# First merge piece beside the last attention units, a V job moved forward, four slot numbers raised: a hybrid decoder block on eight cores

## The chip, the cores and the metric

One Trainium2 chip, eight cores, one program. Each core computes half of the query blocks of one of the four sequences (core 2b takes the even 256-token blocks of batch b, core 2b+1 the odd ones), so each core has 2048 own tokens and works with up to 4096 tokens of context. The metric is the device time of the slowest core in microseconds; lower is better.

## The reference, cut to what matters

```python
h = rmsnorm(x, attn_norm_g)
hq, hf, hi, hg, aq, ak, av, gl = split(h @ w_in)
y_hg = hgrn2_mix(hq, hf, hi, hg, lb, out_gain) @ w_branch_hg     # gated linear recurrence, 8 heads
y_at = moba_attention(norm(aq), norm(ak), av, rel_table) @ w_branch_attn   # own block + top 3 blocks
merged = sigmoid(gl[0]) * y_hg + sigmoid(gl[1]) * y_at
x = x + merged @ w_out
x = x + swiglu_ffn(rmsnorm(x, ffn_norm_g))
```

## The kernel before

Everything is written out by hand for the five engines, with semaphores. Four parts follow each other: one long first part (norm of x, both branches), then the merge (`pe_merge`, line 1246), the output projection and the FFN. The change touches the first part and the start of the merge.

**The first part is two streams on the same engines.** The recurrence (HGRN) is cut into 64 groups (8 heads of 8 groups of 512 tokens). Group k begins at step k; a step has 20 slots (`NSLOT`), and each operation of a group has a fixed slot number, counted from the group's first slot: `T_Z` 0 (forget projection, 8 matmuls of 512 columns over four slots), `T_Q` 7 (query projection, two slots of 4 matmuls of 256), `T_G` 10 (gate projection), `T_V` 12 (value projection, four slots), `T_KD` 21 and `T_A` 23 (transposes, scores), `T_SN` 23 (state increments), `T_UP` and `T_CA` 25 (VectorE state update line 984, POOL copies line 1097), `T_O` 28 (outputs, lines 644 and 646), `T_SQ` 29 (ScalarE square, line 785), `T_NS` 31 (sum by a matmul with ones, line 690), `T_RS` 32 (ScalarE ln and exp), `T_M1` 38 (VectorE norm, line 965), `T_OH` 40 (POOL product into `ohgT`, line 1107). So a group runs over two steps, and its second half lies beside the next group's first half. The query projection (line 675) waits for the state update of the group before (`h_S`), the outputs for POOL's copies (`h_Sb`), the sum for ScalarE's square (`h_sq`).

**The other stream is a list, `ITEMS`.** Per head: projection jobs ("k", "q", "v", `JOBS`), of which the first `NPRE` = 15 come ahead of all units, and then 72 attention units "u" (a 256-query block by a 256-key block), with five V jobs among them (`V_AFTER`: after units 8, 22, 36, 48, 62). A K or Q job is 8 matmuls (lines 479, 485), a sum of squares by a matmul with ones on bank 3 (line 494, one item later), ln and exp on ScalarE, and VectorE's norm (`knorm`, line 851, two items later). A V job is 32 matmuls of 128 columns (line 504) and a ScalarE copy (line 743). Behind the last job of those 15 stand the `gates` (line 511: 16 small matmuls with the block means, which wait for the norm of the last Q job); then VectorE selects the blocks (lines 866 to 878), TensorE transposes the masks at units 3 and 10, VectorE copies them (line 887), SP writes them to DRAM (line 1188), waits, and loads them spread over the partitions (line 1198, at most six chunks ahead); VectorE multiplies them into the exponentials (line 896, for unit 7 first, at item u9). A unit is its scores (`qk`, lines 528 to 532), ScalarE's exp (line 736), and five units later (`PVLAG`) `pv` with 4 matmuls (line 559). Unit 7's `pv` so stands at u12. For a query block that is full, VectorE divides (`evac`, lines 921, 925) and SP transposes into `attT` by DMA (line 1204).

**The order.** `item_table` spreads the items evenly by cost over 64 steps: each item has a planned cost (K and Q jobs 1.95, V 1.8, unit 0.7), each slot the planned cost of its HGRN matmuls (`H_COST`), and slot for slot every engine first issues the HGRN step and then the items up to `ITEM_AT`. All engines follow the same order and stand still at the first wait that isn't met. The items end with step 63, slot 19. After that come only the rest of the last group's slots (20 to 40), the `pv` of units 67 to 71, the masks and biases of the last two units and the last `evac`; then the merge.

**The merge** has 32 iterations (8 column tiles of 128 by 4 groups of 512 tokens), each of four pieces of 8 matmuls of 512 columns: `bh` (recurrence branch, line 1259), `ba` (attention branch, line 1263), `g0` and `g1` (the two gates from `hT`, lines 1267, 1272). It waits for all 64 `attT` transposes and the last `ohgT` product before its first matmul. ScalarE's tanh (lines 1281, 1283; the buffers `th0`, `th1` lie over the attention buffers), VectorE's products (1289, 1292) and POOL's sum (1320) follow. Weights of the first two column tiles go into buffers of the first part as those come free: `g0` of tile 0 at POOL's item u64 of head 7 (line 1079), `bh` and `ba` of tile 0 at item x = 13 of head 7, `g1` of tile 0 in slot 4 and all four of tile 1 in slots 12 and 16 of the last group (lines 1116 to 1134).

Of the kernel before, what the change touches and what calls it, by code (L numbers as in the profile page):

```python
# [33 lines left out]
T_L2 = 7  # L34
T_ZL = 7
T_SC = 10
T_Q = 7
T_G = 10
T_V = 12
T_SM = 11  # L40
# [11 lines left out]
T_SN = 23  # L52
T_UP = 25
T_CA = 25
T_O = 28
T_SQ = 29
T_NS = 31
T_RS = 32
T_M1 = 38
T_OH = 40  # L60
T_KM = 21
# [54 lines left out]
def build_program():  # L116
# [166 lines left out]
    def aT(ft):  # L283
        if ft < 8:
            return ohgT[:, ft, :]
        if ft < 16:
# [7 lines left out]


    UNITS = [(s_, n) for s_ in range(8) for n in range(2 * s_ + 2)]
    JOBS = [("k", 0), ("v", 0), ("k", 1), ("q", 0), ("k", 2), ("k", 3), ("q", 1), ("k", 4), ("k", 5), ("q", 2),
            ("k", 6), ("k", 7), ("q", 3), ("v", 1), ("v", 2), ("v", 3), ("v", 4), ("v", 5), ("v", 6), ("v", 7)]
    NPRE = 15
    V_AFTER = {8: 15, 22: 16, 36: 17, 48: 18, 62: 19}  # L300
    JOB_COST = {"k": 1.95, "q": 1.95, "v": 1.8, "u": C_U, "n": C_N}
    KQ_BEFORE = [sum(1 for kind, _ in JOBS[:x] if kind != "v") for x in range(20)]
    LAG = 3
    H_COST = [0.0] * NSLOT
# [9 lines left out]
    for h_ in range(H):  # L314
        for x_, (kind, i_) in enumerate(JOBS[:NPRE]):
            ITEMS.append((h_, kind, x_))
            while h_ == 0 and tiles < min(32 + LAG, 4 + LAG + 5 * x_ // 2 + 3):
                ITEMS.append((0, "n", tiles))
                tiles += 1
            if h_ == 0 and x_ + 1 < NPRE and JOBS[x_ + 1][0] == "k":  # L320
                assert tiles >= 4 * JOBS[x_ + 1][1] + 4 + LAG
        for u_ in range(72):
            ITEMS.append((h_, "u", u_))
            if u_ in V_AFTER:
                ITEMS.append((h_, "v", V_AFTER[u_]))
# [11 lines left out]
    def item_table():  # L337

        table, done, spent = [], 4 + LAG, 0.0
        total = sum(item_cost(i) for i in ITEMS[done:NORM_END]) + NORM_STEPS * sum(H_COST)  # L340
        for x in range(NSLOT * NORM_STEPS):
            spent += H_COST[x % NSLOT]
            while done < NORM_END and spent + 0.5 * item_cost(ITEMS[done]) <= total * (x + 1) / (NSLOT * NORM_STEPS):
                spent += item_cost(ITEMS[done])
                done += 1
            if x % NSLOT == NSLOT - 1 and x < 7 * NSLOT:
                while done < ITEMS.index((0, "n", 4 * (x // NSLOT) + 7 + LAG)) + 1:
                    spent += item_cost(ITEMS[done])
                    done += 1
            table.append(done)  # L350
        table[-1] = NORM_END
        done, spent = NORM_END, 0.0
        slots = (64 - NORM_STEPS) * NSLOT
        total = sum(item_cost(i) for i in ITEMS[NORM_END:]) + (64 - NORM_STEPS) * sum(H_COST)
        for x in range(NSLOT * (NSTEP - NORM_STEPS)):
            spent += H_COST[x % NSLOT]
            while done < len(ITEMS) and spent + 0.5 * item_cost(ITEMS[done]) <= total * (x + 1) / slots:
                spent += item_cost(ITEMS[done])
                done += 1
            if x == slots:  # L360
# [33 lines left out]
    for h_, kind, x_ in ITEMS:  # L394
        if kind == "n":
            if LAG <= x_ < NDMA + LAG:
                users.append(("n", x_ - LAG))
        elif kind == "u":
            users.append(("u", 72 * h_ + x_))
            if x_ in MASK_TR:  # L400
                users.append(("mt", 2 * h_ + MASK_TR[x_]))
        else:
            users.append((kind, 20 * h_ + x_))
            if 3 <= x_ < NPRE:
                FOUR.add(users[-1])
# [37 lines left out]
    def pe_attn(pe):  # L443
# [91 lines left out]
        def pv(h, ui):  # L535
# [25 lines left out]
            if own:  # L561
                mm.then_inc(S["a_pv"], 1)

        pe.wait_ge(S["const"], 5)
        for (h, kind, x), pend in zip(ITEMS, PEND):
            if kind == "n":
                if LAG <= x < NDMA + LAG:
                    norm_tr(x - LAG)
            elif kind == "u":
                qk(h, x)  # L570
                for u in pv_units(x):
                    pv(h, u)
                if x in MASK_TR:
                    masks(h, MASK_TR[x])
            else:
                if kind == "v":
                    v_job(h, x)
                else:
                    kq_job(h, x)
                if x == 0 and h > 0:  # L580
                    for ui in range(72 - PVLAG, 72):
                        pv(h - 1, ui)
                if x == NPRE - 1:
                    gates(h)
            if pend:
                sums(12 * pend[0] + KQ_BEFORE[pend[1]])
            yield
        for ui in range(72 - PVLAG, 72):
            pv(7, ui)


    def pe_step(pe, j, s_):
# [110 lines left out]
    def act_attn(act):  # L703
# [9 lines left out]
        for (h, kind, x), pend in zip(ITEMS, PEND):  # L713
# [13 lines left out]
            elif kind == "u":  # L727
# [7 lines left out]
                else:  # L735
                    act.activation(out=PT[u % 6][:, 0:w], in_=PS[RB[("u", u)]][:, 0:w],  # L736
                                   func=AF.Exp).then_inc(S["a_exp"], 1)
            else:
                bank = RB[(kind, 20 * h + x)]
                if kind == "v":  # L740
                    G = JOBS[x][1]
# [93 lines left out]
    def dve_attn(dve):  # L835
# [94 lines left out]
        for (h, kind, x), pend in zip(ITEMS, PEND2):  # L930
# [3 lines left out]
            elif kind == "u":  # L934
# [8 lines left out]
                    select(h)  # L943
                if x - 1 in MASK_TR:
                    mask_copy(h, MASK_TR[x - 1])
            else:
                if x == 0 and h > 0:
                    mask_mul(h - 1, 70)
# [4 lines left out]
            if pend:  # L953
                knorm(*pend)
            yield
        mask_mul(7, 70)
        bias_mul(7, 70)
        bias_mul(7, 71)
        evac(63)

    def dve_step(dve, j, s_):
        k = grp(j, s_, T_M1)
# [209 lines left out]
    def sp_main(sp):  # L1172
# [51 lines left out]
        for h, kind, x in ITEMS:  # L1224
            if kind in ("k", "q", "v"):
                if x == 1 and h > 0:
                    att_block(8 * h - 1)
                continue
            if kind == "n":
                continue  # L1230
            if x == 0 and h + 1 < H:
                sp.wait_ge(S["bt"], 2 * h + 2)
# [11 lines left out]
        att_block(63)  # L1244

    def pe_merge(pe):
        for b in range(2):
            pe.wait_ge(S[f"a_att{b}"], 512)
        pe.wait_ge(S["h_oh"], 64)
        for it in range(32):  # L1250
            ct, g = it // 4, it % 4
            p, b0 = ct % 2, 4 * (it % 2)
            cols = slice(g * 512, (g + 1) * 512)
            if it >= 2:
                pe.wait_ge(S["m_mb"], it - 1)
            if g == 0:
                pe.wait_ge(S[f"bh_in{p}"], 16 * (ct // 2 + 1))
            for kt in range(8):
                pe.matmul(PS[b0][:], W4["bh"][p][:, kt, :], ohgT[:, kt, cols], start=(kt == 0), stop=(kt == 7))  # L1259
            if g == 0:  # L1260
                pe.wait_ge(S[f"ba_in{p}"], 16 * (ct // 2 + 1))
            for kt in range(8):
                pe.matmul(PS[b0 + 1][:], W4["ba"][p][:, kt, :], attT[:, kt, cols], start=(kt == 0), stop=(kt == 7))  # L1263
            if g == 0:
                pe.wait_ge(S[f"g0_in{p}"], 16 * (ct // 2 + 1))
            for kt in range(8):
                mm = pe.matmul(ps2(b0 + 2), W4["g0"][p][:, kt, :], own512(kt, g), start=(kt == 0), stop=(kt == 7))  # L1267
            mm.then_inc(S["m_mm"], 1)
            if g == 0:
                pe.wait_ge(S[f"g1_in{p}"], 16 * (ct // 2 + 1))  # L1270
            for kt in range(8):
                mm = pe.matmul(ps2(b0 + 3), W4["g1"][p][:, kt, :], own512(kt, g), start=(kt == 0), stop=(kt == 7))  # L1272
            mm.then_inc(S["m_mm"], 1)

    def act_merge(act):
        for it in range(32):
            q, b0 = it % 2, 4 * (it % 2)
# [3 lines left out]
            act.activation(out=th0[q], in_=PS[b0 + 2][:], func=AF.Tanh, scale=0.5).then_inc(S["m_th"], 1)  # L1281
            act.wait_ge(S["m_mm"], 2 * it + 2)
            act.activation(out=th1[q], in_=PS[b0 + 3][:], func=AF.Tanh, scale=0.5).then_inc(S["m_th"], 1)

    def dve_merge(dve):
        for it in range(32):
            q, b0 = it % 2, 4 * (it % 2)
            dve.wait_ge(S["m_th"], 2 * it + 1)
            dve.scalar_tensor_tensor(out=th0[q], in0=th0[q], scalar=1.0, in1=PS[b0][:], op0=ALU.add,  # L1289
                                     op1=ALU.mult).then_inc(S["m_ma"], 1)  # L1290
            dve.wait_ge(S["m_th"], 2 * it + 2)
            dve.scalar_tensor_tensor(out=th1[q], in0=th1[q], scalar=1.0, in1=PS[b0 + 1][:], op0=ALU.add,
                                     op1=ALU.mult).then_inc(S["m_mb"], 1)

    def merge_weights(pool, ct):
# [347 lines left out]
```

## Time and profile before

| | us |
|---|---|
| median of 3 runs | 1919.07 (1916.87 to 1976.74) |
| the profiled execution | 1921.37 |
| its span on the slowest core (core 0) | 1919.8 |
| spans of the eight cores | 1910.9 to 1919.8 |
| TensorE busy | 1764.3 (92%) |
| VectorE, ScalarE, POOL busy | 1089.5, 1014.1, 441.3 |

The profiled execution's own time is 1.6 us over its span and 2.3 us over the median. Matmuls are pipelined and each is shown with its whole latency, so a full TensorE shows by starts that follow each other without a hole rather than by its busy time. The first part reaches to about 1163 us on core 0.

### The profile page before, as it was taken

The page shows a single profiled execution, that of the slowest core. Times are in us where ns is not written, and L with a number is a line of the kernel's source. Part 1 is how long each engine was busy: PE and PEld are TensorE (multiplying, and loading weights), DVE is VectorE, ACT ScalarE, POOL GpSimd, SP SyncE. Part 2 cuts the span into 40 slices and gives each one's busy share as a digit, 9 for nine tenths or more (in the row PEclk, how much of TensorE's full clock was granted, in tenths as well). Part 3 has the DMA queues.
Part 4 walks back from the last instruction along what each step waited for, and adds up shares of the span by engine and source line. Part 5 has one row for each costly group of instructions (what it writes and reads, how often), then busy time and mean ns, then how long its engine had stood idle before and what let it go on. Part 6 is the DMA issues. An engine that isn't in the chain of part 4 may idle for free.

```text
span 1919.8 us, 44365 instructions; the slowest of 8 cores (1910.9 to 1919.8 us)
## 1 busy us (share of the span) xinstructions
PE 1764.3 (92%) x14815; PEld 1121.8 (58%) x14976; DVE 1089.5 (57%) x2412; ACT 1014.1 (53%) x1996; POOL 441.3 (23%) x662
## 2 busy tenths in 40 slices
PE   4768999989989999999899898999998999999999
PEld 3437867768678677686686773444444444444444
DVE  3677877778778687786776881221254334443111
ACT  5767878778788787787787781111143111111000
POOL 3432223223223223122222232233221111110000
PEclk9889999999999999999999998999999999999999
DMA  9553315225135034143131244233194874330332
GB/s 243 156 108 64 64 18 83 40 34 91 16 56 82 17 63 62 23 67 50 39 74 28 53 76 77 35 45 44 30 267 120 105 92 45 35 33 12 113 112 104
DMA packets 174011, 138.02 MB, mean 72 GB/s; under 512 B 105856, under 2 KB 146912, under 8 KB 173792
## 3 DMA queue, kind: packets, MB, share of 16 engines
q1 hardware_dynamic: 94320, 92.70, 20.8%
q0 software_dynamic: 79472, 42.48, 17.5%
q8 instruction: 128, 2.10, 0.5%
q14 instruction: 91, 0.75, 0.1%
HBM read 152.19 MB, written 17.02 MB: 88 GB/s over the span
## 4 chain that ended last, share of the span: by engine, by line
PE 71%; DVE 9%; issue 8%; ACT 7%; POOL 3%; DMA 2%; DVEq 0%; ACTq 0%; SPq 0%; POOLq 0%; another core or an unknown queue 0%
PE ps L1443 8%; PE ps L1462 8%; PE ps L1438 8%; PE ps L479 5%; PE ps L504 4%; PE ps L606 4%; PE ps L559 4%; PE ps L660 4%; PE ps L1259 3%; PE ps L1263 3%; PE ps L1272 3%; PE ps L1267 3%; PE ps L485 2%; PE ps L684 2%; PE ps L675 2%
## 5 line engine op out<-in xcount | busy, mean ns | idle before, releaser
L736 ACT ACTIVATE arena<-ps 128x512 bf16<-128x512 f32 (+1 forms) x560 | 306.4, 593 | 47.1 <-PE ps L532 41.8
L559 PE MATMUL ps<-arena 128*128 128x129 bf16 x2240 | 220.1, 222 | 17.5 <-DVE arena L896 15.0
L559 PEld LDWEIGHTS ps<-arena 128*128 128x128 bf16 x2240 | 169.5, 99 | 41.4 <-issue 26.8
L1472 ACT ACTIVATE arena<-ps 128x512 f32<-128x512 f32 x88 | 52.4, 597 | 247.7 <-PE ps L1438 247.7
L896 DVE TENSOR_TENSOR arena<-arena 128x1024 bf16<-128x1024 bf16 x216 | 164.1, 761 | 32.2 <-ACT arena L736 28.7
L528 PE MATMUL ps<-arena 128*128 128x256 bf16 x576 | 157.2, 274 | 13.8 <-ACT arena L736 7.2
L1438 PE MATMUL ps<-hT,arena 128*128 128x512 bf16 x692 | 165.9, 380 | 4.0 <-DVE ohgT L1483 3.3
L1097 POOL TENSOR_SCALAR arena<-arena 128x128 bf16<-128x128 f32 x256 | 109.9, 447 | 247.9 <-DVE arena L984 217.2
L1443 PE MATMUL ps<-hT,arena 128*128 128x512 bf16 x688 | 165.8, 381 | 0.8
L1102 POOL TENSOR_TENSOR arena<-arena 128x512 f32<-128x512 f32 x64 | 96.1, 1502 | 249.8 <-DVE arena L1003 246.9
L1479 DVE SCALAR_TENSOR_TENSOR arena<-arena,ps 128x512 f32<-128x512 f32 x88 | 60.5, 688 | 153.5 <-ACT arena L1472 153.5
L606 PE MATMUL ps<-hT,arena 128*128 128x512 bf16 x466 | 137.1, 393 | 4.9 <-ACT hT L718 1.4
L532 PE MATMUL ps<-arena 128*128 128x256 bf16 x512 | 140.5, 274 | 0.0
L660 PE MATMUL ps<-arena,hT 128*128 128x128 bf16 x2048 | 139.0, 219 | 0.7 <-issue 0.3
L504 PE MATMUL ps<-arena,hT 128*128 128x128 bf16 x2048 | 125.8, 220 | 0.3
L660 PEld LDWEIGHTS ps<-arena,hT 128*128 128x128 bf16 x2048 | 122.9, 98 | 4.9 <-issue 0.3
L479 PE MATMUL ps<-hT,arena 128*128 128x512 bf16 x491 | 120.3, 387 | 3.1 <-ACT hT L718 1.4
L504 PEld LDWEIGHTS ps<-arena,hT 128*128 128x128 bf16 x2048 | 118.9, 98 | 2.8 <-issue 0.4
L1438 PEld LDWEIGHTS ps<-hT,arena 128*128 128x128 bf16 x704 | 68.8, 98 | 86.1 <-issue 4.0
L1443 PEld LDWEIGHTS ps<-hT,arena 128*128 128x128 bf16 x704 | 69.2, 98 | 84.1 <-issue 1.9
L1289 DVE SCALAR_TENSOR_TENSOR arena<-arena,ps 128x512 f32<-128x512 f32 x32 | 22.0, 688 | 153.0 <-ACT arena L1281 153.0
L851 DVE SCALAR_TENSOR_TENSOR arena<-ps,arena 128x512 bf16<-128x512 f32 x96 | 71.7, 747 | 61.5 <-ACT arena L711 61.3
(186 smaller groups left out, 3426.8 us busy)
## 6 DMA issues: line engine op xcount, KB each, us to landing
arena<-mask_d SPq DMA_DIRECT2D x216, 128.0 KB, 4.1
arena<-w_in POOLq DMA_DIRECT2D x72, 256.0 KB, 6.8
attT<-x_seq SPq DMA_DIRECT2D x16, 512.0 KB, 7.2
ohgT<-x_seq SPq DMA_DIRECT2D x16, 512.0 KB, 8.5
hT<-x_seq SPq DMA_DIRECT2D x16, 512.0 KB, 10.6
out<-hT SPq DMA_DIRECT2D x16, 512.0 KB, 8.7
hT<-out SPq DMA_DIRECT2D x32, 256.0 KB, 2.7
out<-hT SPq DMA_DIRECT2D x32, 256.0 KB, 2.0
```

What stands on the lines that cost most here:

```text
L479: mm = pe.matmul(PS[bank][:], Wk[:, kt, :], hT[:, kt, i * 512:(i + 1) * 512], start=(kt == 0), stop=(kt == 7))
L504: mm = pe.matmul(PS[bank][:, i * 128:(i + 1) * 128], hT[:, kt, t0:t0 + 128], Wv[:, kt, :], start=(kt == 0), stop=(kt == 7))
L528: pe.matmul(PS[bank][:, 0:256], ka, QT[:, q0:q0 + 256], start=True, stop=True)
L532: mm = pe.matmul(PS[bank][:, 256:512], kb, QT[:, q0:q0 + 256], start=True, stop=True)
L559: mm = pe.matmul(O[:, qi * 130:qi * 130 + 129], P[:, c:c + 128], Vaug[:, 2 * n + r_, 0:129], start=(n == 0 and r_ == 0 and qi == 0), stop= ...
L606: mm = pe.matmul(PS[5][:], Wf[:, kt, :], hT[:, kt, G * 512:(G + 1) * 512], start=(kt == 0), stop=(kt == 7))
L660: mm = pe.matmul(PS[5][:, i * 128:(i + 1) * 128], hT[:, kt, t0:t0 + 128], Wi[:, kt, :], start=(kt == 0), stop=(kt == 7))
L736: act.activation(out=PT[u % 6][:, 0:w], in_=PS[RB[("u", u)]][:, 0:w], func=AF.Exp).then_inc(S["a_exp"], 1)
L896: dve.tensor_tensor(out=P, in0=P, in1=mk.unsqueeze(2).broadcast_to([128, 2, 2, 256]), op=ALU.mult).then_inc(S["a_mul"], 1)
L1438: mm = pe.matmul(PS[b0][:], Wg5[p][:, kt, :], h2T[:, kt, cols], start=(kt == 0), stop=(kt == 7))
L1443: mm = pe.matmul(PS[b0 + 1][:], Wu5[p][:, kt, :], h2T[:, kt, cols], start=(kt == 0), stop=(kt == 7))
L1462: mm = pe.matmul(PS[it % 4][:], aT(ft)[:, tt * 128:(tt + 1) * 128], Wd5[ch][:, ft, :], start=(ft == 0), stop=(ft == NFT - 1))
```

## The change

Four things are done.

- `JOBS` is reordered and `NPRE` goes from 15 to 17: V job 1 moves from behind Q3 to the place ahead of K2, and V jobs 3 and 4, which stood after units 8 and 22, move ahead of the units. Behind Q3, and so ahead of the gates, now stand V2, V3 and V4 (before: V1, V2). Two lines go by the position 13 in the list (`if x == 13`, ScalarE's bias table and POOL's loads of the next head's K and Q weights); that position was the job behind Q3 and is now Q3 itself.
- `T_O` 28 to 29, `T_SQ` 29 to 30, `T_NS` 31 to 33, `T_RS` 32 to 34, `T_Q` 7 to 8.
- The first merge iteration becomes four items "m" at the end of the list (in the order `g1`, `g0`, `bh`, `ba`, in banks that the attention uses), with the last `pv`s between them; the items are spread over 14 slots more (`slots += T_RS - NSLOT`), to slot 34 of the last group.
- The second merge iteration onward stays in `pe_merge`, with the single big wait replaced by waits for what each piece reads; in it `ba` goes ahead of `bh`. The big wait moves to ScalarE, ahead of the first tanh.

```diff
-T_Q = 7
+T_Q = 8
-T_O = 28
-T_SQ = 29
-T_NS = 31
-T_RS = 32
+T_O = 29
+T_SQ = 30
+T_NS = 33
+T_RS = 34
...
-    JOBS = [("k", 0), ("v", 0), ("k", 1), ("q", 0), ("k", 2), ("k", 3), ("q", 1), ("k", 4), ("k", 5), ("q", 2),
-            ("k", 6), ("k", 7), ("q", 3), ("v", 1), ("v", 2), ("v", 3), ("v", 4), ("v", 5), ("v", 6), ("v", 7)]
-    NPRE = 15
-    V_AFTER = {8: 15, 22: 16, 36: 17, 48: 18, 62: 19}
-    JOB_COST = {"k": 1.95, "q": 1.95, "v": 1.8, "u": C_U, "n": C_N}
+    JOBS = [("k", 0), ("v", 0), ("k", 1), ("q", 0), ("v", 1), ("k", 2), ("k", 3), ("q", 1), ("k", 4), ("k", 5),
+            ("q", 2), ("k", 6), ("k", 7), ("q", 3), ("v", 2), ("v", 3), ("v", 4), ("v", 5), ("v", 6), ("v", 7)]
+    NPRE = 17
+    V_AFTER = {36: 17, 48: 18, 62: 19}
+    JOB_COST = {"k": 1.95, "q": 1.95, "v": 1.8, "u": C_U, "n": C_N, "m": 1.8}
...
+    ITEMS += [(7, "m", i_) for i_ in range(4)]
...
+        slots += T_RS - NSLOT
...
+        def merge_first(i):
+            if i == 0:
+                pe.wait_ge(S["a_tm"], 63)
+                pe.wait_ge(S["g1_in0"], 16)
+                for kt in range(8):
+                    pe.matmul(ps2(M0["g1"]), W4["g1"][0][:, kt, :], own512(kt, 0), start=(kt == 0), stop=(kt == 7))
+                return
+            bank = ring("m", i)
+            if i == 1:
+                pe.wait_ge(S["g0_in0"], 16)
...
+            elif i == 2:
+                pe.wait_ge(S["bh_in0"], 16)
+                pe.wait_ge(S["h_oh"], 58)
...
+                mm.then_inc(S["m_mm"], 2)
...
+            elif kind == "m":
+                merge_first(x)
+                for ui in ((67, 68), (69, 70), (71,), ())[x]:
+                    pv(7, ui)
...
-        for ui in range(72 - PVLAG, 72):
-            pv(7, ui)
...
+            elif kind == "m":
+                if x == 0:
+                    mask_mul(7, 70)
+                    bias_mul(7, 70)
+                elif x == 1:
+                    bias_mul(7, 71)
+                elif x == 3:
+                    evac(63)
...
     def pe_merge(pe):
-        for b in range(2):
-            pe.wait_ge(S[f"a_att{b}"], 512)
-        pe.wait_ge(S["h_oh"], 64)
-        for it in range(32):
+        for it in range(1, 32):
...
+            if it == 1:
+                pe.wait_ge(S["h_vt"], 64)
+            elif it >= 2:
                 pe.wait_ge(S["m_mb"], it - 1)
...
+            if it < 4:
+                for b in range(2):
+                    pe.wait_ge(S[f"a_att{b}"], 16 * (29 + g))
...
     def act_merge(act):
+        for b in range(2):
+            act.wait_ge(S[f"a_att{b}"], 512)
+        act.wait_ge(S["h_oh"], 64)
```

## Rows read from the trace of the kernel before

**Rows 1.** Stretches of head 3: jobs, units (start:end, us, busy of each engine, clock, DMA)

```profile
495.00:541.00 46.00, 44.26 (x406) 29.33 (x409) 30.73 (x71) 35.48 (x73) 9.91 (x15) 1.00 0.05 8
542.00:580.00 38.00, 34.18 (x423) 27.82 (x424) 30.68 (x94) 29.56 (x62) 9.32 (x15) 1.00 0.44 69
580.00:625.00 45.00, 42.91 (x547) 36.11 (x548) 38.00 (x89) 37.09 (x78) 14.64 (x22) 1.00 0.50 79
```

**Rows 2.** Waits of TensorE, 240 to 1140 us (us, times, longest)

```profile
PE ps L511 <- DVE arena L851: 6.8, 6, 1.6
PE ps L675 <- DVE arena L984: 6.4, 8, 3.4
PE ps L690 <- ACT arena L785: 6.1, 6, 1.3
PE ps L644 <- POOL arena L1097: 5.6, 13, 0.7
```

**Rows 3.** Waits of TensorE, 0 to 1150 us

```profile
PE ps L494 <- ACT arena L749: 13.7, 4, 5.2
```

**Rows 4.** Timeline of TensorE at the end of the first part (start, us)

```profile
1149.06 0.38 PE L615 MATMUL ps<-ident,arena 128*128 128x128 bf16 x4
...
1153.71 0.27 PE L644 MATMUL ps<-arena 128*128 128x64 bf16 x2 [2.25 <-POOL arena L1097]
...
1154.92 0.37 PE L690 MATMUL ps<-arena,ones_bf 128*128 128x256 bf16 x1 [0.62 <-ACT arena L785]
...
1158.08 0.92 PE L559 MATMUL ps<-arena 128*128 128x129 bf16 x7 [1.49 <-DVE arena L913]
1163.03 3.19 PE L1259 MATMUL ps<-ohgT,arena 128*128 128x512 bf16 x7 [4.02 <-DMA attT<-arena]
...
1171.36 1.89 PE L1259 MATMUL ps<-ohgT,arena 128*128 128x512 bf16 x8
1173.09 1.89 PE L1263 MATMUL ps<-attT,arena 128*128 128x512 bf16 x8
```

**Rows 5.** Stretches of the same tail (columns as in rows 1)

```profile
1150.00:1155.00 5.00, 1.28 (x15) 0.93 (x15) 2.14 (x7) 0.43 (x2) 1.41 (x4) 0.77 1.23 184
1155.00:1163.00 8.00, 2.51 (x20) 2.11 (x21) 2.26 (x6) 0.80 (x2) 0.82 (x2) 0.50 0.04 8
```

**Rows 6.** Timeline of TensorE: two units in succession, one V job

```profile
603.37 0.27 PE L528 MATMUL ps<-arena 128*128 128x256 bf16 x1
...
603.82 0.27 PE L528 MATMUL ps<-arena 128*128 128x256 bf16 x1
...
612.27 1.95 PE L504 MATMUL ps<-arena,hT 128*128 128x128 bf16 x32
614.05 1.04 PE L684 MATMUL ps<-hT,arena 128*128 128x256 bf16 x8
```

**Rows 7.** Timeline of ScalarE, start of the merge

```profile
1169.88 1.28 ACT L1281 ACT_TABLE_LOAD   x1 [13.54 <-PE ps L1267]
```

**Rows 8.** Timeline of VectorE, start of the merge

```profile
1172.49 0.68 DVE L1292 SCALAR_TENSOR_TENSOR arena<-arena,ps 128x512 f32<-128x512 f32 x1
```

**Rows 9.** Timeline of POOL at the last group: a merge weight load

```profile
1145.09 0.56 POOL L1079 DMA_DIRECT2D arena<-w_in  x1
```

**Rows 10.** DMA issues, 1125 to 1160 us (median us to landing)

```profile
arena<-w_in POOLq DMA_DIRECT2D x4, 256.0 KB, 7.2
```

**Rows 11.** Timeline of VectorE, head 2: mask copy and first mask product

```profile
415.36 0.41 DVE L887 COPY arena<-ps 16x512 bf16<-16x512 bf16 x1
...
422.38 0.68 DVE L896 TENSOR_TENSOR arena<-arena 128x1024 bf16<-128x1024 bf16 x1
```

**Rows 12.** Timeline of SP, head 2: first mask loads

```profile
417.49 2.44 SPq L1198 DMA_DIRECT2D arena<-mask_d  x4
```

**Rows 13.** Line 1198 alone, 140 to 1150 us: who waited (us, times), landing

```profile
  DVE arena L896: 2.3, 2
...
DMA to landing us min/median/max: 2.8/4.1/9.8
```

More of the change, by code:

```diff
@@ L401, in build_program @@
                 users.append(("mt", 2 * h_ + MASK_TR[x_]))
+        elif kind == "m":
+            if x_ >= 1:
+                users.append(("m", x_))
         else:
@@ L411, in build_program, with merge_bank @@
         seen[RB[u_]] = u_
+    M0 = {"bh": RB[("m", 2)], "ba": RB[("m", 3)], "g0": RB[("m", 1)], "g1": 3}
+    def merge_bank(it, part):
+        if it == 0:
+            return M0[part]
+        return 4 * (it % 2) + ("bh", "ba", "g0", "g1").index(part)
     class Stream:
@@ L562, in pv @@
                 mm.then_inc(S["a_pv"], 1)
+        def merge_first(i):
[8 more added lines that the diff above has]
+                pe.wait_ge(S["g0_in0"], 16)
+                for kt in range(8):
+                    pe.matmul(ps2(bank), W4["g0"][0][:, kt, :], own512(kt, 0), start=(kt == 0), stop=(kt == 7))
+            elif i == 2:
+                pe.wait_ge(S["bh_in0"], 16)
+                pe.wait_ge(S["h_oh"], 58)
+                for kt in range(8):
+                    pe.matmul(PS[bank][:], W4["bh"][0][:, kt, :], ohgT[:, kt, 0:512], start=(kt == 0), stop=(kt == 7))
+            else:
+                pe.wait_ge(S["ba_in0"], 16)
+                for b in range(2):
+                    pe.wait_ge(S[f"a_att{b}"], 16 * 29)
+                for kt in range(8):
+                    mm = pe.matmul(PS[bank][:], W4["ba"][0][:, kt, :], attT[:, kt, 0:512], start=(kt == 0),
+                                   stop=(kt == 7))
+                mm.then_inc(S["m_mm"], 2)
         pe.wait_ge(S["const"], 5)
@@ L737, in act_attn @@
                                    func=AF.Exp).then_inc(S["a_exp"], 1)
-            else:
+            elif kind != "m":
                 bank = RB[(kind, 20 * h + x)]
@@ L945, in dve_attn @@
                     mask_copy(h, MASK_TR[x - 1])
+            elif kind == "m":
+                if x == 0:
[5 more added lines that the diff above has]
+                    evac(63)
             else:
@@ L955, in dve_attn @@
             yield
[L956 to L959, printed above, removed]
     def dve_step(dve, j, s_):
@@ L1228, in sp_main @@
                 continue
-            if kind == "n":
+            if kind in ("n", "m"):
                 continue
@@ L1246, in pe_merge @@
     def pe_merge(pe):
-        for b in range(2):
-            pe.wait_ge(S[f"a_att{b}"], 512)
-        pe.wait_ge(S["h_oh"], 64)
-        for it in range(32):
+        for it in range(1, 32):
             ct, g = it // 4, it % 4
-            p, b0 = ct % 2, 4 * (it % 2)
+            p = ct % 2
             cols = slice(g * 512, (g + 1) * 512)
-            if it >= 2:
+            if it == 1:
+                pe.wait_ge(S["h_vt"], 64)
+            elif it >= 2:
                 pe.wait_ge(S["m_mb"], it - 1)
             if g == 0:
+                pe.wait_ge(S[f"ba_in{p}"], 16 * (ct // 2 + 1))
+            if it < 4:
+                for b in range(2):
+                    pe.wait_ge(S[f"a_att{b}"], 16 * (29 + g))
+            for kt in range(8):
+                pe.matmul(PS[merge_bank(it, "ba")][:], W4["ba"][p][:, kt, :], attT[:, kt, cols], start=(kt == 0),
+                          stop=(kt == 7))
+            if g == 0:
                 pe.wait_ge(S[f"bh_in{p}"], 16 * (ct // 2 + 1))
+            if it == 1:
+                pe.wait_ge(S["a_tm"], 64)
+            if it < 4:
+                pe.wait_ge(S["h_oh"], 58 + 2 * g)
             for kt in range(8):
[L1259 to L1263, printed above, removed]
+                pe.matmul(PS[merge_bank(it, "bh")][:], W4["bh"][p][:, kt, :], ohgT[:, kt, cols], start=(kt == 0),
+                          stop=(kt == 7))
             if g == 0:
                 pe.wait_ge(S[f"g0_in{p}"], 16 * (ct // 2 + 1))
+            if it == 1:
+                pe.wait_ge(S["h_S"], 192)
             for kt in range(8):
-                mm = pe.matmul(ps2(b0 + 2), W4["g0"][p][:, kt, :], own512(kt, g), start=(kt == 0), stop=(kt == 7))
+                mm = pe.matmul(ps2(merge_bank(it, "g0")), W4["g0"][p][:, kt, :], own512(kt, g), start=(kt == 0),
+                               stop=(kt == 7))
             mm.then_inc(S["m_mm"], 1)
@@ L1270, in pe_merge @@
                 pe.wait_ge(S[f"g1_in{p}"], 16 * (ct // 2 + 1))
+            if it == 1:
+                pe.wait_ge(S["h_m1"], 64)
             for kt in range(8):
-                mm = pe.matmul(ps2(b0 + 3), W4["g1"][p][:, kt, :], own512(kt, g), start=(kt == 0), stop=(kt == 7))
+                mm = pe.matmul(ps2(merge_bank(it, "g1")), W4["g1"][p][:, kt, :], own512(kt, g), start=(kt == 0),
+                               stop=(kt == 7))
             mm.then_inc(S["m_mm"], 1)
     def act_merge(act):
+        for b in range(2):
+            act.wait_ge(S[f"a_att{b}"], 512)
+        act.wait_ge(S["h_oh"], 64)
         for it in range(32):
-            q, b0 = it % 2, 4 * (it % 2)
+            q = it % 2
             act.wait_ge(S["m_mm"], 2 * it + 1)
@@ L1280, in act_merge @@
                 act.wait_ge(S["m_mg"], it - 1)
-            act.activation(out=th0[q], in_=PS[b0 + 2][:], func=AF.Tanh, scale=0.5).then_inc(S["m_th"], 1)
+            act.activation(out=th0[q], in_=PS[merge_bank(it, "g0")][:], func=AF.Tanh, scale=0.5).then_inc(S["m_th"], 1)
             act.wait_ge(S["m_mm"], 2 * it + 2)
-            act.activation(out=th1[q], in_=PS[b0 + 3][:], func=AF.Tanh, scale=0.5).then_inc(S["m_th"], 1)
+            act.activation(out=th1[q], in_=PS[merge_bank(it, "g1")][:], func=AF.Tanh, scale=0.5).then_inc(S["m_th"], 1)
     def dve_merge(dve):
         for it in range(32):
-            q, b0 = it % 2, 4 * (it % 2)
+            q = it % 2
             dve.wait_ge(S["m_th"], 2 * it + 1)
-            dve.scalar_tensor_tensor(out=th0[q], in0=th0[q], scalar=1.0, in1=PS[b0][:], op0=ALU.add,
+            dve.scalar_tensor_tensor(out=th0[q], in0=th0[q], scalar=1.0, in1=PS[merge_bank(it, "bh")][:], op0=ALU.add,
                                      op1=ALU.mult).then_inc(S["m_ma"], 1)
             dve.wait_ge(S["m_th"], 2 * it + 2)
-            dve.scalar_tensor_tensor(out=th1[q], in0=th1[q], scalar=1.0, in1=PS[b0 + 1][:], op0=ALU.add,
+            dve.scalar_tensor_tensor(out=th1[q], in0=th1[q], scalar=1.0, in1=PS[merge_bank(it, "ba")][:], op0=ALU.add,
                                      op1=ALU.mult).then_inc(S["m_mb"], 1)
```

## The prediction

> **What bounds the kernel now.** I read the busy time by stretches first, then TensorE's waits, then the timeline at the seam between the first part and the merge. In a job stretch (46 us of head 3) TensorE is busy 44.26 us and ScalarE 35.48; in the first 38 us of units TensorE has 34.18, ScalarE 29.56, VectorE 30.68; in the next 45 us 42.91, 37.09, 38.00 [rows 1]. The reader is to see two regimes: jobs are filled by TensorE, with single holes at the same places in each head; units have TensorE, ScalarE and VectorE within some 15%, and each waits for another in turn, most of all behind the gates (3.8 us of 38 unfilled). The waits name the holes between 240 and 1140 us: gates for the last Q norm 6.8 us in 6, query projection for the state update 6.4 in 8 (one of 3.4), sum of squares for ScalarE's square 6.1 in 6, outputs for POOL's copies 5.6 in 13 [rows 2]. That is 24.9 us, 1.3% of the run, and all four are aimed at. The seam is the other hole: from the last group's transposes at 1149.06 to the second merge iteration at 1171.36 [rows 4], with the granted clock at 0.77 and then 0.50 [rows 5].
>
> **The seam, step by step.** The stretch is 22.3 us. TensorE's work in it: the first iteration at the rate of later pieces, 4 x (1173.09 - 1171.36) = 6.9 us; the last five `pv`s, about half of a unit's 0.45 us each [rows 4, 6], 1.1 us; the last group's 19 small matmuls at the V job's 1.78 / 32 = 0.056 us [rows 6], 1.0 us. So 13.3 us are hole or slow clock: the chain transposes to sum (1149.06 to 1154.92, with POOL 2.25 and ScalarE 0.62), VectorE 1.49 at the end, 4.02 for the last transposing DMA [rows 4], and the first pieces at half clock. Afterwards (the planner's loop, evaluated for both lists) units 65 to 71 lie in slots 22 to 28 of the last group, `g1` in slot 31, `g0`, `bh`, `ba` in slot 34. Beside the 5.9 us of that chain TensorE then has 7 x 0.45 + 1.7 + 0.9 = 5.8 us of work, and the DMA is waited for by ScalarE. What is late next: the third iteration waits for VectorE's first pair. From the end of the last `pv` that takes 4.02 us to the DMA, then from the start of ScalarE's table load to the end of the product 1169.88 to 1173.17, 3.3 us [rows 4, 7, 8], together 7.3; TensorE has `ba` and a whole iteration to do, 1.7 + 6.9 = 8.6. Hidden, by 1.3 us. The weight load that is close is `g0` of tile 0: POOL issues it at item u64, now slot 19, behind the four loads of slots 12 and 16, where it stood among them at 1145.09 [rows 9]. A load lands 7.2 us after issue in the median [rows 10], and all were in by 1155 [rows 5], 9.9 us after. TensorE reaches `g0` about 3.15 + 1.7 + 1.0 us of work and 2.3 us of holes after slot 19, 8.2 us: in time by the first, late by 1.7 us by the second. I keep 2.3 us of holes in all and take 11 us as the gain (bounds 8 and 13.3).
>
> The Trainium skill ("DMA: Bandwidth & Descriptors", "Issuing engines are not separate DMA queues") has all issuers' transfers interleave on the same 16 engines. The rows agree (a DMA share of 1.23 while the weights come, rows 5); by it the last mask loads, now later too, slow the weights: 1.7 us less gain.
>
> **The V job ahead of the gates.** Between Q3's sum and the gates stand two V jobs, afterwards three. One is 1.78 us [rows 6], the longest gate wait 1.6 [rows 2], so all 6.8 us go. They lie in the TensorE-filled stretch; I take 6 (bounds 0 and 6.8).
>
> **The sum two slots later.** Square to sum was two slots and becomes three, with V matmuls between. The three stretches of rows 1 are one head, 129 us for 8 steps of 20 slots: 0.81 us a slot [rows 1]. The longest wait is 1.3 [rows 2]; a slot and a part of the value projection cover it. Also in job stretches: 5.5 of 6.1 us.
>
> **Query projection and outputs a slot later.** 0.81 us covers each of the 13 output waits (longest 0.7) and all query waits but the long one, which keeps 2.6: 5.6 + 3.8 = 9.4 us gross. In the timeline these lie beside units, where TensorE, once ahead, waits for exps and masks instead; I take half, 4.7 us (bounds 0 and 9.4). `T_RS` moves to 34 and its second half to 35, three slots ahead of VectorE's norm at 38: nothing waits there.
>
> **V jobs 3 and 4 out of the units.** This is work moved, not removed, and the cost. After units 8 and 22 they gave ScalarE and VectorE 1.8 us each to catch up; now units 0 to 36 run with none. If both were pure cover, 8 x 2 x 1.78 = 28.5 us come back; if units are as full without, 0; a gain is excluded, since none of the work goes away. The 38 us stretch has 10% unfilled with two V jobs in it and the later, with V jobs too, 5% [rows 1]: nearer to 0 than to all. I take 1 us per head, 8 us.
>
> **The mask chain.** From unit 4 to unit 9 the planner leaves 9 slots on average before, 6 afterwards: 2.6 us less. In head 2 the copy starts at 415.36, the first load is issued at 417.49 and the product runs at 422.38 [rows 11, 12], 7.0 us; a load lands after 4.1 us in the median [rows 13], so at 6.2. Slack 0.8 turns into 1.8 us of waiting on VectorE, per head once here and about once more at unit 21 (18 slots from u11 to u23, 14 afterwards). Queued behind it on VectorE are biases, the state update and the next scans; TensorE wants unit 7 only at u12, three units later, which hides most. So far VectorE waited 2.3 us in 2 for such loads [rows 13]. Bounds 0 and 16 x 1.8 = 29 us; I take 2, by the small row.
>
> **The rest.** In head 0 TensorE waits 13.7 us in 4 for ScalarE around the first jobs [rows 3]; V1 ahead of K2 is work for such a hole: -1.5 us (bounds -1.8 and 0). At list position 13 POOL now waits for Q3's matmuls themselves before two weight loads; behind it stand the state copies, in two heads (1 and 6) close by: +0.5. ScalarE's two bias exps move by one job: 0. Three more V outputs before the gates use bank 4: 0.
>
> **Sum** against the profiled 1921.4: -11 - 6 - 5.5 - 4.7 + 8 + 2 - 1.5 + 0.5 = -18.2, so 1903; the median of the runs lies 2.3 lower than the profiled execution: 1901. Own range, 1888 to 1911.
>
> **Rivals.**
> A. *The units pay (slower).* VectorE stops for the masks twice a head and passes it on: 29 us, V cover 8 or more. With the seam, gates and sum kept (22.5), query and output gains lost: 1919 - 22.5 - 1.5 + 29 + 8 = 1932. It decides from about 1.4 us lost by TensorE per stop. For: the 0.8 us of slack. Against: three units between product and `pv`. Chance 0.1.
> B. *The waits only move.* In jobs ScalarE's norms set the pace, in units exps and masks; only the seam is gained, and 2 us of masks are lost: 1919 - 11 + 2 = 1910. For: no engine but TensorE is over 85% in a stretch of rows 1, yet holes come at each head in the same places, as where chains bind. Against: 32 matmuls of a V job start in 1.78 us without a hole. Chance 0.22.
> C. *All holds*: 13.3 + 6.8 + 6.1 + 9.4 + 1.8, nothing given back: 1919 - 37.4 = 1882. Chance 0.1.
> D. *The first iteration is where it is said to be, but held up*: `g0`'s weights or a bank late, the seam gives 5 instead of 11: 1907. Chance 0.08.
> The forecast has 0.5.
>
> The Trainium skill ("Perfetto Trace Analysis", "Identifying the Most-Contended Engine") judges TensorE by weight-load time instead of matmul time. Weight loads are 29.33 of 46 us in jobs [rows 1], so by it TensorE has room there and B is right: 1910; the matmul starts [rows 6] say it has none.
>
> **How the numbers follow.** The forecast, B, C and D lie between 1882 and 1911; A reaches 1932. 1882 to 1924 leaves out most of A and the edge of C, under 2 in 10. About 2% (38 us) either way is what a measurement of this kernel can tell from no change. Faster by over that, under 1881, is the edge of C: 0.06. Slower, over 1957, would need more than both bounds of the cost: 0.01. Within: 0.93.
>
> **What would show it.** Right: no wait of line 511 over 0.3 us; line 690 and line 644 near nothing; the granted clock at 1.00 through the seam; the second iteration's first matmul 10 to 12 us nearer to the last group's transposes; ScalarE's first tanh behind the last transposing DMA, and no wait of the third iteration. Wrong: long waits of line 896 for mask loads with TensorE idle at line 559 behind them; 38 us of early units as slow with two V jobs fewer; idle TensorE at the `g0` item. A job stretch that is longer by more than the two V jobs' 3.6 us would show B.

## The result and the profile after

1907.34 us in the median against 1919.59, a ratio of 0.9939 (95% interval 0.9927 to 0.9952): by the ratio 11.7 us faster, and so within the 2% either way that the prediction gave 0.93. The forecast was 1901, 18 us faster; the range held. Runs of a kernel that came out some per cent longer with a lower clock on one die are left out of the ratios and of every number below. Kernels are compared by the median of what is left ("median" in the table of the experiments), since the kernel before differs between the sets of runs.

The profiled execution took 1905.56 us, with a span of 1904.0 on core 5, the slowest. The seam first, against [rows 4]; the timeline of TensorE (start, us; L655 are the last group's transposes, L581 to L598 the four pieces of the first iteration, L1305 the second):

```profile
1140.09 0.38 PE L655 MATMUL ps<-ident,arena 128*128 128x128 bf16 x4 [1.21 <-ACT arena L851]
...
1145.89 1.89 PE L581 MATMUL ps<-hT,arena 128*128 128x512 bf16 x8
1147.61 0.62 PE L571 MATMUL ps<-arena 128*128 128x129 bf16 x8
1148.07 0.27 PE L730 MATMUL ps<-arena,ones_bf 128*128 128x256 bf16 x1
1149.11 1.89 PE L587 MATMUL ps<-hT,arena 128*128 128x512 bf16 x8 [0.76 <-DMA arena<-w_in]
...
1153.19 1.89 PE L598 MATMUL ps<-attT,arena 128*128 128x512 bf16 x8
1154.91 1.89 PE L1305 MATMUL ps<-attT,arena 128*128 128x512 bf16 x8
```

The same stretches as in [rows 5] in kind (start:end, us, busy of PE, PEld, DVE, ACT, POOL, then granted clock, DMA share, GB/s):

```profile
1140.00:1145.00 5.00, 4.29 (x54) 3.57 (x54) 4.57 (x10) 4.33 (x9) 1.93 (x3) 1.00 1.64 155
1145.00:1155.00 10.00, 8.58 (x59) 4.63 (x60) 1.92 (x7) 1.21 (x4) 0.69 (x3) 1.00 0.26 47
```

And ScalarE, against [rows 7]:

```profile
1156.78 1.28 ACT L1342 ACT_TABLE_LOAD   x1 [7.39 <-DMA attT<-arena]
```

The stretch is 14.8 us instead of 22.3, with seven more units in it (3.2 us): 10.6 us won, where 11 was taken. The clock stays at 1.00. The item `g0` waits 0.76 us for its weights, and from there on TensorE goes on without a hole while ScalarE alone stands still for the last transpose.

Now the long part. TensorE's waits from 240 to 1140 us, against [rows 2] (L523, L715, L730, L684 are the lines 511, 675, 690, 644 of before):

```profile
PE ps L571 <- DVE arena L936: 17.2, 27, 1.9
PE ps L540 <- DVE arena L927: 9.9, 8, 2.5
PE ps L540 <- ACT arena L776: 8.3, 24, 0.7
PE ps L664 <- DVE arena L1014: 5.8, 10, 1.6
PE ps L655 <- ACT arena L851: 5.5, 13, 1.0
PE ps L530 <- ACT arena L776: 3.5, 4, 1.3
...
PE ps L730 <- ACT arena L825: 1.0, 3, 0.3
...
PE ps L684 <- POOL arena L1141: 0.5, 1, 0.5
PE ps L715 <- DVE arena L1028: 0.2, 1, 0.2
```

Two lines of the same view of the kernel before, for `pv` on the mask product and for the scores on the mask copy:

```profile
PE ps L559 <- DVE arena L896: 12.5, 18, 1.1
...
PE ps L528 <- DVE arena L887: 2.8, 4, 1.6
```

The four waits that were aimed at are nearly gone: 24.9 us have become 1.7. And nearly 22 us more stand at other lines. Scores waiting for the mask copy (L540 on L927) were 2.8 us and are 9.9; `pv` on the mask product (L571 on L936) 12.5 and 17.2; scores on ScalarE's exp (L540 on L776) 4.8 and 8.3; the recurrence's transposes and scores (L655, L664) and the mask transposes (L530 on L776) together 8.3 and 14.8. These are core 0 before and core 5 after, the slowest of each. As a mean over the eight cores all waits of TensorE between 240 and 1120 us sum to 56.9 us before and 57.9 after. So the list of waits after says "given back", but not which part of the change gave it back.

### The profile page after: what moved, and what is told of

It reads as the page before. It is cut to its first block, busy times and chain, and to the rows that moved or that the text cites. A ratio compares the mean times of both kernels' runs of the same rounds, so it can differ in the third digit from the quotient of the medians.

```text
span 1904.0 us, 44546 instructions; the slowest of 8 cores (1895.3 to 1904.0 us)
## 1 busy us (share of the span) xinstructions
PE 1766.3 (93%) x14976; PEld 1117.2 (59%) x14976; DVE 1093.7 (57%) x2412; ACT 1019.8 (54%) x1996; POOL 442.1 (23%) x662
## 3 DMA queue, kind: packets, MB, share of 16 engines
q0 software_dynamic: 79472, 42.48, 17.8%
## 4 chain that ended last, share of the span: by engine, by line
PE 71%; DVE 9%; issue 8%; ACT 6%; DMA 4%; POOL 2%; DVEq 0%; SPq 0%; ACTq 0%; POOLq 0%
PE ps L1499 8%; PE ps L1504 8%; PE ps L1523 8%; PE ps L516 5%; PE ps L491 5%; PE ps L700 4%; PE ps L646 4%; PE ps L571 4%; PE ps L1329 3%; PE ps L1321 3%; PE ps L1314 3%; PE ps L1305 3%; PE ps L715 2%; PE ps L724 2%; PE ps L497 2%
## 5 line engine op out<-in xcount | busy, mean ns | idle before, releaser
L776 ACT ACTIVATE arena<-ps 128x512 bf16<-128x512 f32 (+1 forms) x560 | 304.0, 591 | 48.6 <-PE ps L544 41.3
L571 PE MATMUL ps<-arena 128*128 128x129 bf16 x2240 | 217.9, 220 | 21.8 <-DVE arena L936 19.0
L571 PEld LDWEIGHTS ps<-arena 128*128 128x128 bf16 x2240 | 166.2, 98 | 49.6 <-issue 35.2
L540 PE MATMUL ps<-arena 128*128 128x256 bf16 x576 | 156.0, 272 | 24.9 <-DVE arena L927 10.8
L936 DVE TENSOR_TENSOR arena<-arena 128x1024 bf16<-128x1024 bf16 x216 | 162.8, 756 | 24.0 <-ACT arena L776 12.2
L1499 PE MATMUL ps<-hT,arena 128*128 128x512 bf16 x704 | 168.0, 382 | 3.3 <-DVE ohgT L1544 3.3
L1504 PE MATMUL ps<-hT,arena 128*128 128x512 bf16 x704 | 167.6, 381 | 0.0
L646 PE MATMUL ps<-hT,arena 128*128 128x512 bf16 x512 | 145.7, 389 | 2.0 <-ACT hT L758 1.4
L491 PE MATMUL ps<-hT,arena 128*128 128x512 bf16 x512 | 124.4, 388 | 0.9 <-ACT hT L758 0.9
L1151 POOL TENSOR_TENSOR ohgT<-arena 128x256 bf16<-128x256 f32 x64 | 50.0, 781 | 229.8 <-DVE arena L1009 223.3
```

What stands on the lines that cost most here:

```text
L491: mm = pe.matmul(PS[bank][:], Wk[:, kt, :], hT[:, kt, i * 512:(i + 1) * 512], start=(kt == 0), stop=(kt == 7))
L540: pe.matmul(PS[bank][:, 0:256], ka, QT[:, q0:q0 + 256], start=True, stop=True)
L571: mm = pe.matmul(O[:, qi * 130:qi * 130 + 129], P[:, c:c + 128], Vaug[:, 2 * n + r_, 0:129], start=(n == 0 and r_ == 0 and qi == 0), stop= ...
L646: mm = pe.matmul(PS[5][:], Wf[:, kt, :], hT[:, kt, G * 512:(G + 1) * 512], start=(kt == 0), stop=(kt == 7))
L936: dve.tensor_tensor(out=P, in0=P, in1=mk.unsqueeze(2).broadcast_to([128, 2, 2, 256]), op=ALU.mult).then_inc(S["a_mul"], 1)
L1499: mm = pe.matmul(PS[b0][:], Wg5[p][:, kt, :], h2T[:, kt, cols], start=(kt == 0), stop=(kt == 7))
```

## The experiments

Three parts can be undone one by one: the seam, the job order (with the V jobs' places), the slot numbers. (Five slot numbers were raised and three V jobs moved; the title has four and one.) Afterwards the job order was taken apart. "Median" is in us; the kernel before lies at 1917.8 (first set: e1 to e4), 1916 to 1919 and 1930 to 1933 (second set: e5 to e8, hence the wide intervals), 1918.8 (third set: e9 to e12). The medians of e5 and e9 rest on two executions each, that of e10 on three.

| kernel | seam | slots | V jobs ahead of the gates; among the units | ratio (95% interval) | median |
|---|---|---|---|---|---|
| the change | yes | yes | V2 to V4, with V1 ahead of K2; after 36, 48, 62 | 0.9939 (0.9927 to 0.9952) | 1906.8 |
| e1 | yes | no | as before | 0.9959 (0.9947 to 0.9972) | 1909.8 |
| e2 | no | no | as the change | 1.0056 (1.0043 to 1.0069) | 1929.6 |
| e3 | no | yes | as before | 0.9961 (0.9946 to 0.9976) | 1909.0 |
| e4 | yes | yes | as before | 0.9878 (0.9864 to 0.9892) | 1895.0 |
| e5 | yes | yes | V1 to V3; V4 after 22, 36, 48, 62 | 0.9882 (0.9813 to 0.9952) | 1901.9 |
| e6 | yes | yes | V1 to V3; V4 after 8, 36, 48, 62 | 0.9847 (0.9806 to 0.9889) | 1894.1 |
| e7 | yes | yes | V2, V3, with V1 ahead of K2; V4 after 8, 36, 48, 62 | 0.9862 (0.9816 to 0.9909) | 1898.2 |
| e8 | yes | yes | the change, ones for masks | 0.9842 (0.9795 to 0.9889) | 1893.3 |
| e9 | yes | yes | as before, ones for masks | - | 1894.0 |
| e10 | yes | yes | V1 to V3; V4 after 8, then 24, 44, 62 | 0.9872 (0.9844 to 0.9901) | 1895.2 |
| e11 | yes | yes, but `T_Q` 7 | as before | 0.9898 (0.9873 to 0.9923) | 1900.2 |
| e12 | no | no | as before, planned unit cost 0.71 | 0.9990 (0.9976 to 1.0004) | 1917.7 |

From the traces, as the mean over eight cores: when the last group's transposes and the second merge iteration start, and how long TensorE had half clock between 200 us and the start of those transposes. All are us.

```
          transposes  second iteration  half clock
before      1145.7        1167.9          11.1
change      1138.9        1153.7           9.0
e1          1143.2        1158.1           7.7
e2          1153.1        1175.9          14.5
e3          1134.0        1156.9           6.0
e4          1127.9        1142.2           7.7
e8          1128.0        1142.8           1.7
e9          1125.9        1141.4           5.5
```

**The three parts.** e1 is the change with

```diff
-T_Q = 8
+T_Q = 7
-T_O = 29
+T_O = 28
-T_SQ = 30
+T_SQ = 29
-T_NS = 33
+T_NS = 31
-T_RS = 34
+T_RS = 32
-    NPRE = 17
-    V_AFTER = {36: 17, 48: 18, 62: 19}
+    NPRE = 15
+    V_AFTER = {8: 15, 22: 16, 36: 17, 48: 18, 62: 19}
```

and `JOBS` as before. e2 and e3 are the kernel before with the new job order, or with the new slot numbers, alone; e4 is the change with the old job order.

e1: 

> The first merge iteration as items, the big wait moved to ScalarE; job order and slot numbers as before. All theories: the seam alone is worth 22.3 - 14.8 us from the last group's transposes to the second iteration, plus 3.2 us for the seven units that now lie inside it, 10.6 us; so 0.9945 of before (1909). If the time falls by under 6 us, the shift of all items by up to 14 slots costs something elsewhere; if by over 14, it helps.

e2: 

> Job order, count of early jobs and unit positions of V jobs as changed; seam and slot numbers as before. Theory 1 (the V jobs' leaving the units is what eats the gain): the gate wait of 6.8 us goes, the mask waits of VectorE rise from 2 to about 10 us and pass to TensorE; slower by 3 to 12 us. Theory 2 (removed waits only move, whichever they are): within 3 us of before. The prediction's own prices (-6 gates, -1.5 head 0, +8 and +2 for the units) give +2.5 us.

e3: 

> The five slot numbers as changed; seam and job order as before. Theory 1: with the V jobs still among the units the waits for POOL's copies, the state update and the square go without a new one: faster by 8 to 12 us (0.994 to 0.996). Theory 2: within 3 us of before, the same sum of waits at other lines. The prediction's prices give -10.2 us.

e4: 

> Seam and slot numbers as changed, job order as before. Theory 1: -10.6 and -10, about 1899, and so 8 us faster than the whole change (1907). Theory 2: as the seam alone, about 1908, level with the whole change.

The seam alone gives 7.9 us, the slots alone 7.5, the job order alone costs 10.7, and without it the change is 23.4 us faster than before, 11.8 faster than as it was made. Theory 2 falls by e2 and e4: waits don't just move whatever is done, one part takes them back. Seam and slots together give 6 to 8 us more than the sum of both. The clock of the long part isn't the reason: ahead of the last transposes e3 has 6.0 us at half clock and e4 7.7. In the seam, which e3 leaves as it was, half clock lasts 16.2 us per core against 13.7 before; at half a microsecond lost for each that is 1.3 us at most. Against the one profiled execution of before those transposes start 2.5 us earlier with the seam alone, 11.7 with the slots alone and 17.8 with both, so 3.6 us of the surplus already stand there. What brings it stays open.

**What of the job order costs it.** Two things can: the V jobs gave the loads of the masks their time (1a), or they gave ScalarE and VectorE time in general (1b). e5 and e6 bring one V job back to different places, and e7 also undoes the third job ahead of the gates. e8 leaves out the selection of blocks: VectorE multiplies with ones and waits for no load, while SP still issues all loads, and waits for a buffer's last load before it refills it. e9 is the same on e4.

```diff
-    NPRE = 17
-    V_AFTER = {36: 17, 48: 18, 62: 19}
+    NPRE = 16
+    V_AFTER = {22: 16, 36: 17, 48: 18, 62: 19}   # e5, with the JOBS of before
+    V_AFTER = {8: 16, 36: 17, 48: 18, 62: 19}    # e6, with the JOBS of before; e7, with the new ones
...
-            dve.wait_ge(S[f"mk_in{c % NCHUNK}"], 16 * (c // NCHUNK + 1))
-                dve.tensor_tensor(out=P, in0=P, in1=mk.unsqueeze(2).broadcast_to([128, 2, 2, 256]),
+                dve.tensor_tensor(out=P, in0=P, in1=ones_bf[:].unsqueeze(1).broadcast_to([128, 8, 128]),   # e8, e9
```

e5: 

> Seam and slot numbers as changed; V1, V2, V3 behind Q3 (three jobs ahead of the gates), V4 after unit 22, none after unit 8. Theory 1a (the mask loads, which VectorE waits for at item u9, need the V job after unit 8 as their cover): the gate waits of 6.1 us go, the mask waits come; 1893 to 1901, not better than with the old job order (1895). Theory 1b (units only need some V job now and then, wherever): one V job less among them costs half of what two cost, (11.7 + 6.1) / 2 = 8.9, less 6.1 gained: 1898.

e6: 

> As the run before, but V4 after unit 8 and none after unit 22. Theory 1a: the gate waits go and the mask loads keep their cover: 1889 to 1892, faster than the run before by 4 us or more. Theory 1b: level with the run before within 2 us.

e7: 

> The whole change with V4 back among the units, after unit 8; V1 stays ahead of K2 and two V jobs (V2, V3) stand behind Q3 as before the change. Theory 1a: the cover is back, the gate waits are back too: 1893 to 1898. If V1 ahead of K2 is worth 1.5 us in head 0 as the prediction has it, it equals the run before plus the gate waits of 6 us less 1.5.

e8: 

> The whole change, but VectorE multiplies every chunk with ones instead of the loaded masks and waits for no load, so the selection of blocks is left out; all mask copies, stores and loads are still done. Theory 1a: VectorE's waits for loads (10.8 us in 7) are the source of most of what the job order costs: faster than the whole change by 6 to 10 us, 1897 to 1901. Theory 1b: under 3 us, 1904 to 1908.

e9: 

> Seam and slot numbers as changed with the old job order, and VectorE multiplies with ones and waits for no mask load, so the selection of blocks is left out. The control for the run with ones on the whole change (about 1893 there against 1907). Theory 1a: here the V job after unit 8 already covers the loads (VectorE waits 3.2 us for them), so at most 4 us faster than 1895: 1891 to 1895. If it falls by 10 us or more too, the edit gains by something other than the loads that the job order exposes, and 1a falls.

The same V job is worth 7.8 us more after unit 8 than after unit 22 (e6 1894.1, e5 1901.9), as 1a has it; but both came out 1 to 2 us above what 1a gave them, and e7 (1898.2) lies 0.2 above the upper end of its own. VectorE waited 10.8 us for mask loads in the change, 15.2 in e5 and 1.5 in e6:

```profile
DVE arena L936 <- DMA arena<-mask_d: 10.8, 7, 2.4
```

```profile
DVE arena L936 <- DMA arena<-mask_d: 15.2, 9, 4.8
```

```profile
DVE arena L936 <- DMA arena<-mask_d: 1.5, 2, 1.3
```

Without the waits for loads the change is 13.5 us faster (e8), the old job order only 1.0 (e9, the control). The difference, 12.5 us, is as much as the whole job order costs net (11.8), so 1a stands, and more of it than expected: 6 to 10 us had been written down. It doesn't say that V jobs among the units are worth nothing otherwise (1b). With ones the change is level with the old order, but it is also free of the gates' waits, which are still 6.1 us in e9. How a load reaches TensorE shows in head 2 of the change. VectorE's timeline, against [rows 11]:

```profile
414.32 0.40 DVE L927 COPY arena<-ps 16x512 bf16<-16x512 bf16 x1
...
419.84 0.69 DVE L936 TENSOR_TENSOR arena<-arena 128x1024 bf16<-128x1024 bf16 x1 [2.36 <-DMA arena<-mask_d]
...
423.22 0.67 DVE L927 COPY arena<-ps 16x1024 bf16<-16x1024 bf16 x1
```

TensorE's, a little later:

```profile
421.13 0.39 PE L571 MATMUL ps<-arena 128*128 128x129 bf16 x4
424.04 0.37 PE L540 MATMUL ps<-arena 128*128 128x256 bf16 x1 [2.52 <-DVE arena L927]
424.21 0.42 PE L544 MATMUL ps<-arena 128*128 128x256 bf16 x1
```

And the stretches around it (columns as above):

```profile
418.00:421.00 3.00, 2.66 (x36) 2.17 (x35) 1.16 (x3) 2.95 (x7) 0.00 (x0) 1.00 0.74 186
421.00:424.00 3.00, 0.52 (x8) 0.32 (x5) 2.62 (x8) 1.13 (x3) 1.92 (x4) 0.96 0.36 87
424.00:427.50 3.50, 3.46 (x24) 2.75 (x25) 3.29 (x10) 0.98 (x2) 0.28 (x1) 0.55 0.16 14
```

VectorE stops 2.36 us for the first load. Behind that product stand the state update, another mask product and an `evac`, and then the copy of the second mask half. That copy frees the PSUM bank into which the mask transposes went, the next scores need that bank, and TensorE stands 2.52 us. Then the clock falls to 0.55 for the 3.5 us that follow. In the kernel before, the product ran 7.0 us after the copy [rows 11]; here it would have run at about 417.5, 3.2 us after it, and the load came at 5.5. In e8 TensorE's waits at the same places are

```profile
PE ps L571 <- DVE arena L934: 14.6, 24, 1.5
...
PE ps L540 <- DVE arena L927: 5.3, 7, 1.2
```

The scores' wait for the mask copy so falls from 9.9 us to 5.3, `pv`'s from 17.2 to 14.6, and the half clock from 9.0 us to 1.7, of which half is time lost: 4.6 + 2.6 + 3.6 = 10.8 of the 13.5 us on the slowest cores, 9.0 as the mean over the eight cores. The rest isn't traced.

**The gates, the slots, and placing by itself.** e10 is e6 and e11 is e4, e12 the kernel before, with

```diff
-    V_AFTER = {8: 16, 36: 17, 48: 18, 62: 19}
+    V_AFTER = {8: 16, 24: 17, 44: 18, 62: 19}   # e10
...
-T_Q = 8
+T_Q = 7   # e11
...
-C_U = 0.7
+C_U = 0.71   # e12
```

e10: 

> Three V jobs ahead of the gates, V4 after unit 8, and the remaining three spread evenly (after units 24, 44, 62). If the missing V job near unit 22 is what takes back the 6 us of gate waits (1894 with V4 after unit 8, level with the old order), it comes back here: 1888 to 1891. If the place of the later ones is indifferent: 1893 to 1896.

e11: 

> Seam and slot numbers as changed with the old job order, but the query projection back in slot 7. The prediction's share of it is half of 3.8 us: 1897. If the waits only move between the lines: 1895. If the query projection carries most of what the slot numbers give (16 us beside the seam): 1902 or more.

e12: 

> The kernel before with the planned cost of a unit at 0.71 instead of 0.70: nothing is added, removed or moved in its order, but 99 of the 1320 slots end one item earlier or later. It measures how much the time moves by where items fall alone. If placing is indifferent: within 2 us of before. If placing alone is worth as much as the terms of this study: 4 us or more, either way.

With three V jobs ahead of the gates and V4 after unit 8 no gate wait is left, and nothing is won against the old job order: e6 1894.1, e10 1895.2, e4 1895.0. The waits of e4, where the gates still wait 6.1 us (L523):

```profile
PE ps L523 <- DVE arena L891: 6.1, 5, 1.7
...
PE ps L655 <- ACT arena L851: 4.9, 15, 0.5
PE ps L540 <- DVE arena L927: 4.4, 8, 0.9
...
PE ps L530 <- ACT arena L776: 1.0, 2, 0.5
```

and of e6:

```profile
PE ps L540 <- DVE arena L927: 8.3, 10, 1.8
PE ps L655 <- ACT arena L851: 7.3, 17, 1.2
...
PE ps L530 <- ACT arena L776: 3.3, 3, 1.3
```

6.1 us are gone and 8.6 have come, at the masks and at the recurrence's exps (core 0 and core 5, the slowest of each). But e4 also has one V job more among its units, after unit 22. e7 separates the two: its units are those of e6, and its gates wait again,

```profile
PE ps L523 <- DVE arena L891: 6.5, 5, 2.0
```

and it is 4.1 us slower than e6 (2.7 by the mean of all cores' spans). So the gates' waits are worth some 3 to 4 us, and the V job that is missing in e6 costs about as much. That is an estimate: e7 has V1 ahead of K2 besides, and the two sets of five executions overlap in one. e10's guess, that a V job near unit 22 was missing, falls in this form: one taken there from unit 36 brings nothing back. The query projection's slot is worth 5.2 us (e11 against e4), the other four numbers 9.6 (e11 against e1). e12, with 99 slots that end one item earlier or later, moves by 1.1 us, which can't be told from nothing; this one re-placing gives no sign that the larger differences above are luck of placing.

## Why the prediction was right, and where its steps were not

- **The seam: right.** 10.6 us in the trace for 11. The sign given for it, the second iteration 10 to 12 us nearer to the last transposes, holds only with the seven units counted; the distance itself shrank by 7.5. ScalarE's wait for the last transpose stood beside a full TensorE, as worked out, and the third iteration didn't wait. The load behind four others cost 0.76 us. With the Trainium skill's interleaving of all issuers on the same engines ("DMA: Bandwidth & Descriptors", "Issuing engines are not separate DMA queues") the prediction made 1.7 of it; the stretch had a DMA share of 1.64, and the measured delay is between none and that. Alone (e1) the seam gave 7.9 us of the metric.
- **The slot numbers: right, with the size open.** 10.2 us were taken (5.5 for the sum, 4.7 for the rest); 7.5 were measured alone and 14.8 on top of the seam. The query projection was mis-sized most: half of 3.8 us were taken, 5.2 measured. "I take half" roughly fits the waits: from e1 to e4 those of the query projection, the outputs and the sum fall by 16 us (18.1 to 2.0), and the scores' wait for ScalarE's exp rises from 4.2 to 11.6. It doesn't fit the time, and where the rest of the 14.8 us comes from is not shown. With 7.5 us for the slots alone rival B falls there, and so does the number that one of the Trainium skill's two ways of judging TensorE, the one by weight loads ("Perfetto Trace Analysis", "Identifying the Most-Contended Engine"), gave: it would have left only the seam, 1910, and e4 is at 1895.
- **The gates: right, too large.** 6 us were taken. With the units alike 4.1 are measured (e6 against e7), 0.9 against e4, whose units have one V job more. The wait was there and went, but right behind the gates stand the masks and a stretch in which VectorE, ScalarE and the loads set the pace, with 10% of 38 us unfilled [rows 1], and part of the time was lost again there, as rival B says.
- **V jobs out of the units: the step failed.** 8 us were taken for lost time to catch up and 2 for the mask loads. The masks cost 12.5 (13.5 by e8 less 1.0 by e9). With 11.8 us for the whole job order (e4 against the change) and 4.1 gained at the gates, 11.8 + 4.1 - 12.5 = 3.4 us are left for the catching up; that is an estimate, as rough as the 4.1. The slack of 0.8 us and 1.8 us of waiting per stop were worked out, and VectorE's wait in head 2 was 2.36. What failed is that `pv`'s later place "hides most": in head 2 TensorE didn't wait for the late product, it waited for the bank of the mask copy, which stood in VectorE's queue behind that product, and then ran at a clock of 0.55. That was rival A's mechanism, at less than its price.
- **Head 0: the step failed.** V1 ahead of K2 was to give 1.5 us. With V1 there or behind Q3 the first gates stand at 143.3 and 143.1 us (e7, e6, mean over eight cores). Between 60 and 150 us on core 5 TensorE's wait for ScalarE at the sums of squares (L494, now L506) falls from 13.9 us before to 12.2 after, but the recurrence's transposes (L615, now L655) wait 5.8 us instead of 1.0.

The sum came out 6.5 us short. Seam and slots together gave 23.4 us for 21.2; the job order cost 11.8 for 3.0 (0.5 of it for the loads at list position 13): the masks 12.5 for 2, the catching up about 3.4 for 8, the gates gave 4.1 for 6 and head 0 nothing for 1.5. The range held, with the measured time between the forecast and rival B (1910). That the sum was off by no more is in part luck: the masks alone were short by 10.5 us, and the catching up (4.6 less) and the surplus of seam and slots (2.2) made up for 6.8 of that. Rival D's 1907 meets the number, but not by its mechanism, for the seam gave 10.6 us in the trace and `g0` was late by only 0.76.

## What to carry to other kernels

When filler work is moved to cover a wait, look first at what it covers where it stands: here a load of 6 us whose slack was under a microsecond in the rows of before. And follow a late engine through all that its queue holds next, buffers that it frees among them, not only to the consumer of the late result. Undoing the parts one by one found a kernel at 1895 us, better than before by 1.2% and than the change by 0.6%: the seam and the slots with the old job order.

## What the runs showed that I had not expected

A single hole of 2.5 us in the middle of dense matmuls was followed by 3.5 us at a granted clock of 0.55, near the lower of the two levels (1.2 GHz of 2.4), and removing one source of such holes took the time at half clock from 9.0 to 1.7 us per core (e8). A wait on TensorE is priced too low by its own length where it can bring the clock down.
